# Expert matrices loaded in two halves of 1 MB each

### What is the reference?

```python
def expert_block(args):
    xr, e = args            # 128 rows of 1024
    return (jax.nn.silu(xr @ w_gate[e]) * (xr @ w_up[e])) @ w_down[e]
...
yb = lax.map(expert_block, (xb, blk_e)).reshape(n_rows, D)
y = jnp.zeros((T + 1, D), h.dtype).at[buf_tok].add(yb * buf_w[:, None])[:T]
```

### What does the change do?

Each load of a matrix becomes two loads of 1 MB, with a semaphore each. A half covers two of the four pieces. Half 0 is issued when the first two pieces of the matrix before have been subtracted, half 1 when all four have. ScalarE waits for half 0 ahead of piece 0 and for half 1 ahead of piece 2. To have semaphores for this, three that were used elsewhere are merged into others: `vn_ok` and `a_xn` into `xn_ok`, `a_T1` into `vn_T`, with the counts moved on accordingly.

```diff
-        weights_in, weights_hi, weights_lo = sems("w_in_", 3), sems("w_hi_", 3), sems("w_lo_", 3)
+        weights_in, weights_hi, weights_lo = [sems(f"w_in_{n}_", 2) for n in range(3)], sems("w_hi_", 3), sems("w_lo_", 3)
...
+            def load_half(m, n, e, half):
+                nk = (KD, KD, DE // P)[n] // 2
+                src = a[WEIGHTS[n]][m.l].rearrange("e (k p) n -> p (e k) n", p=P)[:, bass.ds(e * (2 * nk) + half * nk, nk), :]
+                dst = raw[n][:, 2 * half:2 * half + 2, :]
+                dst = dst if n == 2 else dst.rearrange("p c (k n) -> p (c k) n", n=DE)
+                sp.dma_start(dst, src).then_inc(m.w_in[n][half], 16)
+
             def load_matrix(m, n, e):
-                nk = (KD, KD, DE // P)[n]
-                src = a[WEIGHTS[n]][m.l].rearrange("e (k p) n -> p (e k) n", p=P)[:, bass.ds(e * nk, nk), :]
-                dst = raw[n][:] if n == 2 else raw[n][:].rearrange("p c (k n) -> p (c k) n", n=DE)
-                sp.dma_start(dst, src).then_inc(m.w_in[n], 16)
+                for half in range(2):
+                    load_half(m, n, e, half)
...
                 def load(n, e):
                     before_n = m.n_down + PIECES if n == 2 else m.n_split
-                    sp.wait_ge(m.lo[n], e * PIECES + before_n)
-                    load_matrix(m, n, e)
+                    for half in range(2):
+                        sp.wait_ge(m.lo[n], e * PIECES + (before_n - PIECES // 2 * (1 - half)))
+                        load_half(m, n, e, half)
...
                 def split_hi(n, n_in):
 
-                    act_e.wait_ge(m.w_in[n], n_in)
                     for c in range(PIECES):
+                        if c % 2 == 0:
+                            act_e.wait_ge(m.w_in[n][c // 2], n_in)
                         nc.scalar.activation(part_h[n][:, c, :], raw[n][:, c, :], ACT.Copy).then_inc(m.hi[n], 1)
...
             def T1(i):
-                pe.wait_ge(a_xn, i + 1)
+                pe.wait_ge(xn_ok, 2 * NT + i + 1)
...
-                last.then_inc(a_T1, 1)
+                last.then_inc(vn_T, 1)
```

More of the change, by code:

```diff
@@ L247, in build_trunk @@
             sem(n) for n in ("lag_T", "lag_hi", "lag_lo", "tap_w_ok", "conv_ps", "conv_ev", "conv_T", "v_tok_ok"))
-        ln_ok, ln_rstd, vn_ok, vn_T, vT_ok, mix_ok, mixed = (sem("ln_ok"), sem("ln_rstd"), sem("vn_ok"), sem("vn_T"), sem("vT_ok"),
+        ln_ok, ln_rstd, vn_T, vT_ok, mix_ok, mixed = (sem("ln_ok"), sem("ln_rstd"), sem("vn_T"), sem("vT_ok"),
                                                              sem("mix_ok"), sem("mixed"))
@@ L287, in build_trunk @@
         folded = sem("folded")
-        a_xn, a_T1, a_xnT, a_M, a_ss, a_r, a_nrm, a_T2, a_ev2, a_R, a_qr, a_T3, a_ev3 = (
-            sem(f"a_{n}") for n in ("xn", "T1", "xnT", "M", "ss", "r", "nrm", "T2", "ev2", "R", "qr", "T3", "ev3"))
+        a_xnT, a_M, a_ss, a_r, a_nrm, a_T2, a_ev2, a_R, a_qr, a_T3, a_ev3 = (
+            sem(f"a_{n}") for n in ("xnT", "M", "ss", "r", "nrm", "T2", "ev2", "R", "qr", "T3", "ev3"))
         kq_ps, kq_ev, v_ps, v_ev = (sem(n) for n in ("kq_ps", "kq_ev", "v_ps", "v_ev"))
@@ L449, in _ @@
             sp.wait_ge(mid_out, 16 * NT)
-            sp.wait_ge(a_xn, NT)
+            sp.wait_ge(xn_ok, 3 * NT)
             for n, i in enumerate(WO_ORDER):
@@ L791, in copy_xnT @@
             def copy_xnT(i):
-                act_e.wait_ge(a_T1, i + 1)
+                act_e.wait_ge(vn_T, KD + NT + i + 1)
                 if i >= 2:
@@ L1063, in _ @@
                     i = n + 1
-                    V.tensor_scalar(v_tok[:, i, :], v_tok[:, i, :], mv[:, i, 0:1], rstd[:, i:i + 1], ALU.subtract, ALU.mult).then_inc(vn_ok, 1)
+                    V.tensor_scalar(v_tok[:, i, :], v_tok[:, i, :], mv[:, i, 0:1], rstd[:, i:i + 1], ALU.subtract, ALU.mult).then_inc(xn_ok, 1)
                 if n >= 1:
@@ L1257, in norm_tile @@
                 if i >= 2:
-                    dve.wait_ge(a_T1, i - 1)
+                    dve.wait_ge(vn_T, KD + NT + i - 1)
                 dve.wait_ge(rstd_ok, 1 + NT + i + 1)
-                normalise(xn_t[i % 2][:], i).then_inc(a_xn, 1)
+                normalise(xn_t[i % 2][:], i).then_inc(xn_ok, 1)
             def rotate(dst1, dst2, x1, x2, cs, sn, t):
@@ L1530, in vn_tile @@
             def vn_tile(i):
-                pe.wait_ge(vn_ok, i + 1)
+                pe.wait_ge(xn_ok, NT + i + 1)
                 if i:
```

### Where does the old version spend its time?

How to read it: one execution, slowest core, us unless ns; L and a number is a source line. 1 busy time by engine, 2 the same in 40 slices (tenths; PEclk the granted TensorE clock), 3 DMA queues, 4 the chain that set the end, 5 groups by cost and what they waited for, 6 DMA issues and landing times.

```text
span 2347.7 us, 25492 instructions
## 1 busy us (share of the span) xinstructions
PE 2004.9 (85%) x8949; PEld 1457.5 (62%) x8950; DVE 1274.4 (54%) x1854; ACT 889.4 (38%) x1313; POOL 122.0 (5%) x180
## 2 busy tenths in 40 slices
PE   3899798995399999993898999999992699999980
PEld 3677598453388888882553465555452588887870
DVE  5587497234367776663431144433334465757775
ACT  4321022221256756553433233322111455646651
POOL 0000100000200000001200000000002000000004
PEclk9999899997699999996999969999995799999995
DMA  7487681003657877768300020000105576777777
GB/s 241 144 305 268 247 319 73 27 27 125 251 215 299 314 294 285 293 239 309 137 9 0 26 82 1 1 1 23 61 34 199 188 295 247 275 263 289 297 294 281
DMA packets 160089, 427.23 MB, mean 182 GB/s; under 512 B 13772, under 2 KB 27345, under 8 KB 159697
## 3 DMA queue, kind: packets, MB, share of 16 engines
q1 hardware_dynamic: 131308, 319.80, 37.5%
q10 hardware_dynamic: 15274, 54.63, 6.0%
q0 software_dynamic: 13440, 51.91, 5.9%
HBM read 347.10 MB, written 79.22 MB: 182 GB/s over the span
## 4 chain that ended last, share of the span: by engine, by line
PE 43%; DMA 18%; DVE 8%; issue 6%; ACT 4%; POOL 2%; DVEq 1%; ACTq 0%; SPq 0%; POOLq 0%
PE ps L1387 39%; DMA raw<-in_exp_w_down 14%; PE ps L1384 4%; DVE w_l L1182 4%; ACT w_h L720 2%; POOL sorted_rows L506 1%; DMA raw<-in_exp_w_up 1%; DMA sorted_rows<-h_rows,d_hi 1%; DMA got<-sorted_rows,route_back 1%; DMA got_last<-sorted_rows,g_hi 1%; ACT L751 1%; POOL got_last L523 1%; DMA sorted_rows<-y_sb 0%; DVE rowsT_l L1186 0%; DVE xr L1247 0%
## 5 line engine op out<-in xcount | busy, mean ns | idle before, releaser
L1182 DVE TENSOR_TENSOR w_l<-raw,w_h 128x1024 fp32r<-128x1024 f32 x392 | 453.3, 1218 | 130.2 <-ACT w_h L720 129.9
L720 ACT ACTIVATE w_h<-raw 128x1024 fp32r<-128x1024 f32 x392 | 382.4, 1051 | 282.3 <-DMA raw<-in_exp_w_down 139.3
L1387 PE MATMUL ps<-w_h,rowsT_h 128*128 128x512 f32 x768 | 307.6, 400 | 10.4 <-DVE rowsT_l L1186 10.3
L1387 PE MATMUL ps<-w_h,rowsT_l 128*128 128x512 f32 x768 | 301.7, 393 | 0.0
L1387 PE MATMUL ps<-w_l,rowsT_h 128*128 128x512 f32 x768 | 300.9, 392 | 0.0
L1387 PE MATMUL ps<-ring,hT_h 128*128 128x512 f32 x512 | 165.4, 405 | 19.2 <-DVE hT_l L933 12.0
L1387 PE MATMUL ps<-w_h,hidT_h 128*128 128x512 f32 x400 | 162.4, 406 | 16.4 <-DVE hidT_l L1190 16.4
L1387 PEld LDWEIGHTS ps<-w_h,rowsT_h 128*128 128x128 f32 x768 | 145.4, 189 | 44.1 <-DVE rowsT_l L1186 15.6
L1387 PEld LDWEIGHTS ps<-w_h,rowsT_l 128*128 128x128 f32 x768 | 145.2, 189 | 31.8
L1387 PEld LDWEIGHTS ps<-w_l,rowsT_h 128*128 128x128 f32 x768 | 145.7, 190 | 28.9
L1387 PE MATMUL ps<-w_h,hidT_l 128*128 128x512 f32 x400 | 157.6, 394 | 0.0
(11 more groups left out here) (266 smaller groups left out, 2939.7 us busy)
## 6 DMA issues: line engine op xcount, KB each, us to landing
raw<-in_exp_w_gate SPq DMA_DIRECT2D x32, 2048.0 KB, 9.9
raw<-in_exp_w_up SPq DMA_DIRECT2D x32, 2048.0 KB, 11.8
raw<-in_exp_w_down SPq DMA_DIRECT2D x32, 2048.0 KB, 15.6
ada_t<-in_ada_wT SPq DMA_DIRECT2D x96, 512.0 KB, 5.4
rows<-sorted_rows ACTq DMA_DIRECT2D x52, 512.0 KB, 6.4
sorted_rows<-y_sb ACTq DMA_DIRECT2D x52, 512.0 KB, 6.3
sorted_rows<-rt POOLq DMA_DIRECT2D x8, 2240.0 KB, 38.7
xr<-in_x SPq DMA_DIRECT2D x16, 512.0 KB, 8.4
```

The costliest lines, as they stand in the source:

```text
L720: nc.scalar.activation(part_h[n][:, c, :], raw[n][:, c, :], ACT.Copy).then_inc(m.hi[n], 1)
L1182: V.tensor_tensor(part_l[n][:, c, :], raw[n][:, c, :], part_h[n][:, c, :].bitcast(F32), ALU.subtract).then_inc(m.lo[n], 1)
L1387: return nc.tensor.matmul(dst, w, x, start=first, stop=last)
```

### How fast was the old version?

| | before |
|---|---|
| time, median of 3 runs | 2348.28 us (2348.27 to 2348.94) |
| profiled execution, its own time | 2349.44 us |
| its span in the profile | 2347.7 us |
| TensorE matmul busy | 2004.9 us (85%) |
| VectorE busy | 1274.4 us (54%) |
| ScalarE busy | 889.4 us (38%) |
| ScalarE copies `w_h<-raw` (L720) | 392 of 1051 ns, 382.4 us |
| VectorE subtractions `w_l<-raw,w_h` (L1182) | 392 of 1218 ns, 453.3 us |
| loads of gate, up, down: issue to landing | 9.9, 11.8, 15.6 us (32 each, 2048 KB) |
| ScalarE idle for a down matrix | 139.3 us in 27 waits |
| DMA share of the chain of waits | 18% (down matrices 14%) |

### Faster or slower?

Run time went down by 0.76%.

| | before | after |
|---|---|---|
| time, median of 6 runs each | 2348.61 us (2345.78 to 2350.01) | 2330.06 us (2325.25 to 2337.83) |
| ratio | | 0.9924, 95% interval 0.9908 to 0.9941 |
| profiled execution, its own time | 2349.44 us | 2330.45 us |
| its span | 2347.7 us | 2328.7 us |
| TensorE matmul busy | 2004.9 us (85%) | 1996.3 us (86%) |

The change made the kernel faster by 18.5 us. The first place to look is the expert stream. These are the stretches of the earlier trace rows in the changed kernel, and then a part of the stream of layer 0 in each kernel; the columns are those of the earlier trace rows.

The account below looks back on a forecast made before the run. The prediction took TensorE to bound the kernel where the change acts. Stream ends 3.1, inside the stream 1 and the matmuls behind the gap 0.4 made 4.5 us off 2348.3: 2343.8 us, range 2339 to 2348.5.

Parts of the forecast that it names:

- What bounds the stream: Expert stream: TensorE busy 393.79 of 396.00 us and 411.79 of 416.00 us; waits of ScalarE and VectorE hidden.
- What earlier halves can return inside the stream: Expert streams: at most TensorE's idle 2.21 and 4.21 us, of which 1 us in all was expected back.
- The ends of the streams: Last down matrix of each layer: VectorE's idle 2.07 and 1.07 us before its last four subtractions goes, 3.1 us.
- The 24 matmuls behind the gap: After TensorE's gap at each stream's end: 7.71 us against 5.50 in the stream; 0.4 us back in all.
- No cost of the added transfers and waits: Load queues: 96 more transfers and as many waits cost nothing, as queues have slack; renamed semaphores change no order.
- The way to slower: Earlier halves run beside row loads and stores; late row blocks hold TensorE 0.15 us in each of 48; slower: chance 0.05.
- The sum: Whole kernel: 3.1 + 1 + 0.4 = 4.5 us off 2348.3, giving 2343.8 us.

### Why the prediction missed

- **What bounds the stream.** The prediction said that TensorE bounds it and that the waits of ScalarE and VectorE are hidden. That TensorE is the pace holds: in the changed kernel its blocks follow each other every 17.7 us without idle time. Most waits were hidden too: in the two streams ScalarE waited 124 us for down matrices, and TensorE's blocks were longer by 10.7 us. These 10.7 us are what was not hidden.
- **What earlier halves can return inside the stream: the step that failed.** It set the idle time of TensorE as a ceiling, 2.21 and 4.21 us, and took 1 us of it, because the rest was thought to be VectorE's order of work. The blocks of the two layers together became shorter by 11.6 us. Two things were wrong. The fixed orders of ScalarE and VectorE were not the cause but the carriers. In one block of layer 0 a down matrix kept VectorE idle for 5.07 us, and ScalarE's four copies and VectorE's four subtractions (4.63 us) then ran into the next block. Behind the copies stood ScalarE's `hidT_h` (the rounded part of the block's transposed `hid`), begun 5.76 instead of 0.70 us after the transpose, and behind the subtractions the low parts `hidT_l` and `rowsT_l`, for which TensorE waits. And the ceiling was none: that block had 1.05 us of idle time and was 1.62 us longer than an undisturbed one (19.35 against 17.73 us). By block period instead of idle time the two streams of before show 10.7 us over 17.73 us per block, which was to be read from the trace before. The Trainium skill, "Perfetto Trace Analysis", section "Identifying the Most-Contended Engine", warns that the busy share of matmuls is a poor measure of the distance to the roof and points to the matmul work done and the weight loads' busy time. The traces agree with the warning: in the same 150 us the matmuls were busy for 98.5% before, which leaves 1.5%, and 1.9% more of them were done after (711 against 698). The weight loads' busy time rose by 2.8% (121.54 to 124.89 us) and so was no closer to that 1.9%.
- **The ends of the streams.** It said that VectorE's idle time of 2.07 and 1.07 us ahead of its last subtractions goes and no more, 3.1 us. The two gaps shrank by 3.32 us, to 6.72 us each. The mechanism held; the size held for the execution that it was read from. In a second pair of executions the kernel before lost only 1.1 us there, one of its two ends already taking 6.72 us.
- **The 24 matmuls behind the gap.** Expected 0.4 us back from a shorter gap; they took 7.67 us after 7.71 us. Nothing came back.
- **No cost of the added transfers and waits.** This held: with two transfers alone, both asked for late and waited for together, the kernel took 2332.05 us where the kernel before took 2335.28 us (ratio 0.9985, 0.9965 to 1.0004).
- **The way to slower.** Late row blocks, 0.15 us in each of 48, were to cost 7.2 us. Less the 4.5 us of gains that gives 2351 us, not the 2353 us stated. It did not happen: inside the changed kernel's streams TensorE never waits.
- **The sum.** 4.5 us were forecast, 18.5 us measured. The term that was mis-sized is that of the stream: 1 us, where 11.6 us came. Of the 19.0 us between the two traces 14.9 us lie in blocks and streams' ends; the other 4.1 us lie in parts that differ by as much between runs of one kernel, and what put them there wasn't tried.

The main cause of the measured gain is that matrices, the down matrix above all, now come ahead of their need, where they came late in the kernel before and stretched TensorE's blocks: 11.6 of the 19.0 us between the two traces are shorter blocks (10.7 us of it stretched ones) and 3.3 us shorter ends of the streams. This is shown by moving the lateness on purpose. One more transfer of 512 KB ahead of each down matrix but the first cost the kernel before 38.2 us (2339.15 to 2377.38 us), and its blocks and streams' ends grew by 38.0 us; it cost the changed kernel 1.0 us (2328.98 to 2329.95 us) and its blocks nothing. With two transfers for each matrix, but asked for late and waited for together, the same traffic gave 2367.77 us, so the size of the transfers and the merged semaphores have little or no part in it.

Either half of the change seems enough at the kernel's own traffic: with halves asked for early but waited for together it took 2330.39 us, with halves asked for together and late but each waited for alone 2329.61 us, and with the down matrix alone handled by halves 2330.78 us, all without a stretched block in the one trace of each. By time alone these don't differ from the 2332.05 us of two transfers alone, in whose trace three blocks are stretched, by 3 us in all. How much slack each half gives was not told apart; under the extra traffic neither was run alone.

The size of the gain goes with the kernel before, which stands at the edge: in four sets of runs it took 2348.6, 2335.3, 2339.2 and 2338.6 us, where the changed kernel took 2330.1 us beside the first and 2329.0 us beside the third, and its variants 2329.6 to 2330.8 us beside the second. Its blocks were 11.6 us longer than the changed kernel's in the first set and 6.0 us in the third; in both figures 0.9 us is the difference between undisturbed blocks of 17.73 and 17.69 us. That the rest of the spread follows the stretched blocks is not shown: in the second and fourth sets the kernel before left no trace, and TensorE's clock outside the streams varies as well.

The Trainium skill, "Perfetto Trace Analysis", section "DMA Optimizations", says that splitting transfers into smaller ones may let some start sooner. The runs agree where the request or the wait is split with them: ScalarE's waits for down matrices in the two layers fell from 62.2 and 62.1 us to 0 and 5.6 us, or 7.6 and 8.6 us. Splitting the transfer alone, which lets nothing start sooner, left 64.3 and 61.5 us.

### What carries over to other kernels?

Where a pacing engine looks 99% busy, measure the period of its repeating unit, shortest against longest: the sum of the differences is what its suppliers cost, and idle time understates it. Here a late load was not paid where it landed: follow the engines that handle it, each in its program order, to the next thing for which the pacing engine waits. A single staging buffer can be refilled by halves as it is emptied, which gives slack without more room. Extra traffic on purpose shows whether a kernel has slack or stands at the edge.

### What did the runs show of the hardware?

The kernel before had medians of 2348.6, 2335.3, 2339.2 and 2338.6 us in four sets of runs, the last three on three chips, and ran from 2321.75 to 2343.64 us on one chip. A part of such spread can be TensorE's clock outside the expert streams; this is shown for the changed kernel. Its execution at 2320.61 us and the one at 2330.45 us differ by 11 us between the end of layer 0's expert stream and the routing of layer 1; in the attention the granted clock averaged 0.87 in the first and 0.68 in the second (columns as in the earlier trace rows):

```profile
1350.00:1410.00 60.00, 57.17 (x257) 34.94 (x257) 32.11 (x112) 24.36 (x69) 0.00 (x0) 0.87 0.11 42
```

```profile
1350.00:1410.00 60.00, 58.11 (x209) 34.76 (x209) 25.89 (x93) 18.98 (x57) 0.00 (x0) 0.68 0.05 19
```

With TensorE busy for 57 to 58 of 60 us in both, it did 257 matmuls in one and 209 in the other. Both are the changed kernel, so this has nothing to do with the change, and a single execution of each kernel would have mixed the two effects.

Also unexpected: in some streams the undisturbed block takes 17.69 us and in others 17.73 us, which makes 0.9 us for a stream. It is 17.73 us in all six streams traced with loads of whole matrices, and 17.69 us in 9 of the 16 traced with loads in two halves, in either layer. What sets it wasn't tried.
